# Multiplying the opening gates' two weight chunks as the fifth and sixth units of the mixing stage

### What does this kernel compute?

```python
proj = rms_norm(x, g_mix) @ w_in
qa, ka, va, ra, ga_low, qb, kb, vb = split(proj)
oa = gla_chunked(qa, ka, va, log_a)                # linear attention, 4 heads of 128 values
oa = rms_norm(oa, g_gla_out) * silu(ra)            # ra: the opening gates, 512 columns = chunks C_R, C_R + 1
ob = dilated_mixture(rope(qb), rope(kb), vb)       # 8 heads of 64
x = x + concat(oa, ob) @ w_out
x = x + peer(rms_norm(x, g_peer), ...)             # 128 experts for each token, gathered from HBM
x = x + (p @ w_ple_proj) * sigmoid(rms_norm(x, g_ple) @ w_ple_gate)
```

### What was edited?

The chunks C_R come before C_GV in the list of chunks, and their two products become units 4 and 5. C_R keeps a place of the ring, and C_R + 1 uses tiles of x that are free since the first stage. GpSimd makes the low parts of both. The x_before tiles 6 and 7, which were loaded at that early point, are loaded after unit 5, and tiles 2 and 3 after unit 11 in place of unit 9. The last two units are now those of C_GV + 1. So `outputs(0)` runs ahead of the last unit, and `outputs(1)`, which needs the last unit, behind the first part of the projection; the squares of all four heads follow it. The gates' Silu and their product with g_gla run beside the units. All four output chunks are split ahead of the heads' roots. All four chunks of the projection do their first half ahead of the turn, where three did. The places of later weights change, with the order of three late loads.

```diff
-C_GK, C_KB, C_QB, C_GQ, C_VB, C_GV, C_R, C_OUT, C_WQ, C_PLE, C_GATE, C_END = 0, (1, 3), (2, 4), 5, 6, 8, 10, 12, 16, 24, 25, 29
+C_GK, C_KB, C_QB, C_GQ, C_VB, C_R, C_GV, C_OUT, C_WQ, C_PLE, C_GATE, C_END = 0, (1, 3), (2, 4), 5, 6, 8, 10, 12, 16, 24, 25, 29
...
-    places[C_R + 1] = t[0], t[1]
-    places.update({C_OUT + i: at for i, at in enumerate(((t[2], t[3]), (t[4], ("M", 1)), (("M", 0), ("M", 2)), (t[5], low[1])))})
-    raw = (low[2], high[2], low[0], high[0], own_span, t[0], t[2], t[3])
-    rounded = (high[1], t[1])
+    places[C_R + 1] = t[4], t[5]
+    places.update({C_GV + i: at for i, at in enumerate(((low[2], high[2]), (low[0], high[0])))})
+    places.update({C_OUT + i: at for i, at in enumerate(((low[1], ("M", 0)), (high[1], t[5]), (t[0], ("M", 1)), (t[2], ("M", 2))))})
+    raw = (t[4], t[1], t[3], low[2], high[2], low[0], high[0], low[1])
+    rounded = (own_span, high[1])
     places.update({C_WQ + h: (raw[h], rounded[h % 2]) for h in range(PH)})
-    places[C_PLE] = t[4], low[0]
-    gate = ((t[5], high[0]), (low[1], own_span), (low[2], t[0]), (high[2], high[1]))
+    places[C_PLE] = t[0], t[3]
+    gate = ((t[2], low[2]), (t[5], high[2]), (t[4], low[0]), (t[1], own_span))
...
-        units = [(C_VB + c, t) for ts in ((0, 1), range(2, KT_TILES)) for c in range(2) for t in ts]
+        units = [(C_VB + c, t) for c in range(2) for t in (0, 1)] + [(C_R, OWN), (C_R + 1, OWN)]
+        units += [(C_VB + c, t) for c in range(2) for t in range(2, KT_TILES)]
         KX = len(units)
         units += [("kx", k) for k in range(KD)]
-        units += [(C_GV + c, t) for c in range(2) for t in (OWN, OTHER)] + [(C_R, OWN), (C_R + 1, OWN)]
+        units += [(C_GV + c, t) for c in range(2) for t in (OWN, OTHER)]
...
-        X_ORDER = (*PREFIX[KT_TILES - 2:], *PREFIX[:KT_TILES - 2])
+        X_ORDER = (0, 1, 6, 7, 2, 3)
...
-            for t in PREFIX[KT_TILES - 2:]:
-                load_x_before(t, m["first_done"], NT)
+            W.load(sp, C_R + 1)
             W.load(sp, 4)
             W.load(sp, C_GQ)
             swap_keys(0)
             W.load(sp, C_VB)
             W.load(sp, C_VB + 1)
             swap_keys(1)
+            W.load(sp, C_R)
...
-            W.load(sp, C_GV)
             for t in (0, 1):
                 load_x_before(t, m["unit_done"], units.index((C_VB + 1, 1)) + 1)
+            W.load(sp, C_GV)
+            for t in (6, 7):
+                load_x_before(t, m["unit_done"], units.index((C_R + 1, OWN)) + 1)
             W.load(sp, C_GV + 1)
             for t in (2, 3):
                 load_x_before(t, m["unit_done"], units.index((C_VB + 1, 3)) + 1)
-            for n in (*range(C_R, C_OUT + 4), *range(C_WQ, C_WQ + 5)):
+            for n in range(C_OUT, C_WQ + 5):
...
+            for n in (C_R, C_R + 1):
+                pool.wait_ge(W.hi_done, n)
+                G.tensor_tensor(W.part(n, 1), W.raw(n), W.part(n, 0).bitcast(F32), ALU.subtract).then_inc(m["r_lo"], 1)
...
+            W.hi(act, C_R)
+            W.hi(act, C_R + 1)
...
-                    W.hi(act, C_OUT + 1)
                     W.hi(act, C_OUT + 2)
-                    square_heads()
+                    W.hi(act, C_OUT + 3)
                 if units[u][0] == "kx":
                     kx_part(u - KX)
                 else:
                     copy_unit(u)
                 gate_decays(u)
-                if u in (2, 3):
-                    x_before_hi(X_ORDER[u - 2])
                 if u == 5:
                     keys_hi()
+                if u in (6, 7):
+                    x_before_hi(X_ORDER[u - 6])
+                if u == 7:
                     W.hi(act, C_GV)
-                if u in (6, 7):
-                    x_before_hi(X_ORDER[u - 4])
-                if u == 8:
+                if u in (8, 9):
+                    x_before_hi(X_ORDER[u - 6])
+                if u == 11:
                     W.hi(act, C_GV + 1)
-                if u in (10, 11):
-                    x_before_hi(X_ORDER[u - 6])
-                if u == KX + 2:
-                    W.hi(act, C_R)
+                if u in (12, 13):
+                    x_before_hi(X_ORDER[u - 8])
                 if u == KX + KD:
-                    W.hi(act, C_R + 1)
+                    A(opened, opened, ACT.Silu).then_inc(m["opened"], 1)
+                    W.hi(act, C_OUT)
                 if u == KX + KD + 1:
-                    W.hi(act, C_OUT)
-                if u == KX + KD + 3:
-                    A(o_t[:, 0:1], gT[:, 0:1], ACT.Silu)
-            act.wait_ge(m["unit_copied"], plain[-1])
-            A(opened, opened, ACT.Silu).then_inc(m["opened"], 1)
-            W.hi(act, C_OUT + 3)
+                    W.hi(act, C_OUT + 1)
+            square_heads()
...
-            W.lo(dve, C_GV)
...
-                if u == ATT + 2:
+                if u == ATT + 1:
+                    W.lo(dve, C_GV)
+                if u == ATT + 5:
                     W.lo(dve, C_GV + 1)
-                if u == KX + 3:
-                    W.lo(dve, C_R)
                 if u == KX + KD + 1:
                     copy_state()
-                if u == KX + KD + 2:
-                    W.lo(dve, C_R + 1)
-                if u == KX + KD + 3:
                     W.lo(dve, C_OUT)
+                    dve.wait_ge(m["opened"], 1)
+                    TT(opened, opened, g_gla, ALU.mult).then_inc(m["opened"], 1)
                 if u == ATT + 2 * AH:
-                    W.lo(dve, C_OUT + 1)
-                    W.lo(dve, C_OUT + 2)
+                    for c in range(1, 4):
+                        W.lo(dve, C_OUT + c)
             heads_roots()
-            dve.wait_ge(m["opened"], 1)
-            steps(TT(opened, opened, g_gla, ALU.mult))
+            dve.wait_ge(m["opened"], 2)
             open_heads()
-            W.lo(dve, C_OUT + 3)
...
-                    pe.wait_ge(m["unit_copied"], plain[-1] - 2)
                     pe.wait_ge(m["state_ready"], GH)
+                pe.wait_ge(m["unit_copied"], plain[units.index((C_GV + c, OTHER))])
...
-                if u == ATT + 2 * AH:
+                if u == U - 1:
                     outputs(0)
-                    outputs(1)
...
+                    if C_R <= n < C_GV:
+                        pe.wait_ge(m["r_lo"], n - C_R + 1)
+                    elif units[u - 1][0] != n:
...
-            for c in range(3):
+            for c in range(NC_):
                 project(c, 0, 4)
-                if c == 1:
-                    turn_opened()
+                if c == 0:
+                    outputs(1)
+            turn_opened()
             pe.wait_ge(m["catT_lo"], AP_ + 1)
             for c in range(NC_):
-                project(c, 4 if c < 3 else 0, KD).then_inc(m["out_done"], 1)
+                project(c, 4, KD).then_inc(m["out_done"], 1)
```

More of the change, by code:

```diff
@@ L146, in __init__ @@
         self.left = {}
+        self.first_left = None
     def view(self, place, n, rounded):
@@ L166, in wait_free @@
     def wait_free(self, eng, n, place):
-        before = [m for m in range(n) if place in self.places[m]]
-        if before:
+        before = [m for m in range(n) if place in self.places[m] and m != C_R + 1]
+        if n == C_R + 1:
+            eng.wait_ge(*self.first_left)
+        elif before:
             eng.wait_ge(*self.used[before[-1]])
@@ L181, in wait_landed @@
         place = self.places[n][0]
-        others = (place[0] == "T" or place in FIRST_PLACES) + (place[0] == "T" and place[1] in PREFIX)
+        others = (place[0] == "T" or place in FIRST_PLACES) + (place[0] == "T" and place[1] in PREFIX and n != C_R + 1)
         loads = sum(1 for m in range(1, n + 1) if self.places[m][0] == place) + others
@@ L197, in wait_lo @@
     def wait_lo(self, pe, n):
-        pe.wait_ge(self.lo_done, n)
+        pe.wait_ge(self.lo_done, n if n < C_R else n - 2)
 def inverse_root(nc, steps, v, y, t, half):
@@ L360, in mix_stage @@
                  "cum_ready dq_ready qexp kexp qd_ready kd_ready sufexp kend_ready unit_done unit_copied intra_done "
-                 "attn_zero attn_ready opened kx_done kx_hi kx_lo xb_hi xb_lo kend_hi kend_lo state_done state_ready shared_bank scored topped exped "
+                 "attn_zero attn_ready opened kx_done kx_hi kx_lo xb_hi xb_lo r_lo kend_hi kend_lo state_done state_ready shared_bank scored topped exped "
                  "pT_done pT_ready inv_ready normed mixed o_done o_summed o_ready cat_done catT_hi "
@@ L398, in mix_stage @@
         W.left.update({("T", t): (m["kx_done"], KD if t % 2 else HALF_KD) for t in PREFIX})
+        W.first_left = (m["first_done"], NT)
         W.left.update({("M", 0): (m["kx_done"], KD), **{("M", 1 + i): (m["mixed"], AH) for i in range(3)}})
@@ L476, in sync @@
             sp.dma_start(keys, a["keysT"]).then_inc(s["keys_in"], 16)
-            for n in range(C_WQ + 5, C_GATE + 2):
+            for n in (*range(C_WQ + 5, C_PLE), C_GATE + 1, C_PLE, C_GATE):
                 W.load(sp, n)
@@ L568, in scalar @@
             W.hi(act, C_VB + 1)
```

(23 more changed lines are left out.)

### What does the profiler show before the change?

One profiled execution on the slowest core, in us unless ns is written; L12 is line 12 of the kernel. 1 busy time (PEld: TensorE's weight loads), 2 busy tenths in 40 slices (PEclk: granted clock), 3 DMA queues, 4 the chain that ended last, 5 costly groups with the idle time before them and its releaser, 6 DMA issues.

```text
span 660.9 us, 7089 instructions; the slowest of 8 cores (652.7 to 660.9 us)
## 1 busy us (share of the span) xinstructions
PE 521.0 (79%) x2422; PEld 338.4 (51%) x2422; DVE 402.4 (61%) x892; ACT 297.4 (45%) x638; POOL 204.9 (31%) x165
## 2 busy tenths in 40 slices
PE   8998999999999438768867767777777765875885
PEld 5987899999998314324324324323323332432354
DVE  3647668655478656558557557558558568555555
ACT  4452736654545323444443444443543544535423
POOL 0009522320000323234334234334334343353610
PEclk9999999999999767997998997987998989978779
DMA  8996044135387999999999999999999999999930
GB/s 215 266 341 220 13 165 166 67 128 191 129 319 260 315 333 316 347 344 326 336 330 340 338 343 340 324 340 339 318 347 342 340 340 333 344 338 340 329 139 32
DMA packets 37093, 182.28 MB, mean 276 GB/s; under 512 B 3889, under 2 KB 12482, under 8 KB 17218
## 3 DMA queue, kind: packets, MB, share of 16 engines
q0 software_dynamic: 18752, 134.23, 59.6%
q1 hardware_dynamic: 18306, 47.61, 21.7%
HBM read 180.91 MB, written 0.52 MB: 275 GB/s over the span
## 4 chain that ended last, share of the span: by engine, by line
PE 38%; DMA 33%; DVE 16%; ACT 6%; SPq 4%; issue 2%; POOL 0%; DVEq 0%; ACTq 0%; POOLq 0%
DMA x_rows<-in_experts,x_expert 31%; PE ps L1716 14%; PE ps L974 8%; DVE x_rows L1616 5%; PE ps L983 3%; PE ps L1180 3%; DMA x<-in_x_own 3%; PE ps L1780 2%; SPq L410 2%; DVE big L194 2%; PE ps L1690 1%; DVE w_L L194 1%; PE ps L1267 1%; ACT x_diag L1440 1%; ACT x_weight L1434 1%
## 5 line engine op out<-in xcount | busy, mean ns | idle before, releaser
L1716 PE MATMUL ps<-x_rows,x_diag 128*128 128x512 f32 x508 | 270.5, 666 | 105.2 <-ACT x_diag L1440 104.9
L1616 DVE CUSTOM_DVE_ANT_0 x_rows<-x_rows,xg 128x1024 f32<-128x1024 f32 x128 | 155.9, 1223 | 136.6 <-DMA x_rows<-in_experts,x_expert 135.3
L1396 POOL DMA_INDIRECT x_rows<-in_experts,x_expert x126 | 149.9, 1190 | 253.1 <-PE ps L1716 240.7
L1716 PEld LDWEIGHTS ps<-x_rows,x_diag 128*128 128x128 f32 x508 | 97.6, 210 | 232.3 <-ACT x_diag L1440 151.0
L1431 ACT ACTIVATE x_acts<-x_dots,s_norm 128x1 f32<-128x1 f32 x128 | 37.7, 294 | 216.7 <-DVE x_dots L1616 215.7
L974 PE MATMUL ps<-w_H,big 128*128 128x256 f32 x320 | 60.9, 286 | 0.8 <-ACT m_late_raw L583 0.8
L1440 ACT ACTIVATE x_diag<-s_ident,x_weight 128x128 f32<-128x128 f32 x127 | 51.0, 401 | 4.1
L974 PEld LDWEIGHTS ps<-w_H,big 128*128 128x128 f32 x320 | 50.8, 191 | 1.7 <-ACT m_late_raw L583 1.0
L974 PE MATMUL ps<-w_L,big 128*128 128x256 f32 x160 | 45.3, 283 | 0.0
L1434 ACT ACTIVATE x_weight<-x_gate,x_acts 128x1 f32<-128x1 f32 x128 | 37.7, 295 | 4.2
L194 DVE TENSOR_TENSOR w_L<-w_L_raw,w_H 128x2048 fp32r<-128x2048 f32 x12 | 28.7, 2393 | 10.4 <-ACT w_H L190 10.4
(11 more groups left out here) (323 smaller groups left out, 809.6 us busy)
## 6 DMA issues: line engine op xcount, KB each, us to landing
w_L_raw<-in_w_chunks SPq DMA_DIRECT2D x14, 1024.0 KB, 6.7
big_raw<-in_w_chunks SPq DMA_DIRECT2D x9, 1024.0 KB, 9.7
big_raw<-in_xT SPq DMA_DIRECT2D x8, 512.0 KB, 8.7
big_raw<-in_x_before SPq DMA_DIRECT2D x6, 512.0 KB, 7.6
w_H_raw<-in_w_chunks SPq DMA_DIRECT2D x3, 1024.0 KB, 9.2
x_rows<-in_experts,x_expert POOLq DMA_INDIRECT x126, 13.2
m_late_raw<-in_x_before SPq DMA_DIRECT2D x3, 512.0 KB, 11.6
hT_raw<-in_x_before SPq DMA_DIRECT2D x2, 512.0 KB, 14.0
```

What stands on the lines that cost most here:

```text
L1396: nc.gpsimd.indirect_dma_start(rows[i % RING][:], None, a["experts"], bass.IndirectOffsetOnAxis(ap=expert[:, i:i + 1], axis=0))\
L1616: V.tensor_tensor_reduce(out=u, in0=u, in1=xg[:], scale=1.0, scalar=0.0, op0=ALU.mult, op1=ALU.add, accum_out=dots[:, i:i + 1]).then_inc(m ...
L1716: return mm(ps[:, 4 + half, :], diag[i % DIAG][:], rows[i % RING][:, halves[half]], start=(i == 0), stop=(i == LAST - 1), skip_group_check ...
```

### How long did it take before?

| What | us |
|---|---|
| median of 3 executions (range) | 660.35 (659.64 to 662.1) |
| the profiled execution's own time | 663.13 |
| its span (core 0, the slowest; the cores lie at 652.7 to 660.9) | 660.9 |
| first matmul of unit 4 | 108.83 |
| end of the last unit | 198.25 |
| all wait of TensorE for others from 100 us to the end of the units | 0.8 |
| squares of four heads on ScalarE: outputs ready, end of the last square | 192.29, 194.08 |
| second half of the projection begins | 204.27 |
| last sum of the residual scaled (VectorE) | 212.80 |
| first gather of expert rows begins to land, has landed | 224.22, 240.32 |
| moved by DMA over the whole span | 182.28 MB, mean 276 GB/s |

### What did the forecast say?

TensorE was taken to bound the kernel from 108.8 to 198.3 us; 1.7 us ahead of the kx units plus 2.7 us in the tail made 4.4 us, so 664.0 us, 0.55% slower, range 660.0 to 667.0.

### Faster or slower?

New time over old: 1.0212, so slower.

With the change the kernel takes 675.85 us (median of 4 executions, 674.4 to 676.59), against 661.23 us before: a ratio of 1.0212 (95% interval 1.0186 to 1.0239), 2.1% slower. The profiled execution took 676.59 us with a span of 674.8 us.

The account below looks back on a forecast made before the run.

Parts of the forecast that it names:

- can only help or hurt at hand-overs and in the tail: TensorE's unit stream, 108.8 to 198.3 us: it waits 0.8 us in all, so moving the gates' units forward gains nothing there.
- The wait ahead of the kx units: Before the first kx unit: TensorE stands 1.5 to 2 us for the last tile of x, covered only by a 0.66 us turn.
- The normalisation behind the last unit: Tail: outputs, squares, roots, opening, turning and splitting make 10.9 us from the last unit's end to the projection's second half, before 6.0.
- The stretch behind that: Projection's second half to last scaled residual: VectorE splits two query chunks between the sums; the residual moves 212.8 to 215.5 us.
- Shifts with its start: Expert stage: led by its gathers, it moves the same bytes and only starts later, with no size of its own.

### Why was the prediction wrong?

The forecast was 664.0 us, 0.55% slower, in a range of 660 to 667 us; measured were 675.85 us, 2.1% slower. The direction was right, the size wrong by a factor of almost four.

**The step that failed: that moving the gates' two units forward "can only help or hurt at hand-overs and in the tail".** It counted TensorE's work and took the stream's only wait, 0.8 us, as a sign that nothing could be lost there. But this wait ended at 108.83 us, right ahead of the fifth unit, where TensorE hung on a chain through VectorE, so whatever lengthened that chain was to show. And it left out where the moved chunks' low parts are made. Each of the two is a subtraction of 128 x 2,048 floats on GpSimd, 5.46 and 5.31 us long, and both fall into VectorE's rotation of the keys, which stood in the chain of waits ahead of the fifth unit before the change too. Each holds one VectorE product of 128 x 768 until it has ended: 5.38 and 5.34 us in place of 0.95. From the start of the rotation to the end of the sums' copy it takes 22.84 us in place of 14.00. TensorE stands 9.6 us in place of 0.8, and its granted clock falls to 0.50 within that stand and stays there to about 121 us, which costs about 2 us more. This is the main cause of the loss. With the low parts made by VectorE instead, at 2.3 us each, one of them in an idle stretch of 3.1 us, the ratio to the kernel before fell from 1.0212 to 1.0071: 9.3 us of 14.0 came back. In the kernel before, with one idle GpSimd subtraction and nothing else added, the time rose by 0.93%, 6.1 us, and with two by about 8 us (2.6% in a first comparison, which did not repeat); the stretch of the rotation grew by 4.3 us with one and 8.7 with two.

That VectorE waits here is the rule of the Trainium skill's page "SBUF — State Buffer", section "Who interferes with whom": a VectorE instruction with both inputs in SBUF contends with a GpSimd instruction that reads SBUF; the ports that the two share are locked by one of them, and the order of issue decides which of them waits. The trace agrees on both sides: 5.38 us for the held product, and in the changed kernel 5.46 us for a GpSimd subtraction that began 1.31 us into a VectorE one, against 4.75 us for the single idle one in the kernel before. By this rule the loss could have been foreseen from the diff and the chain.

The kernel before shows it already, on a small scale. Its low parts of x are GpSimd subtractions of 2.41 us, and while the second of them ran, one of six VectorE operations with all inputs in SBUF took 2.60 us in place of 0.47 (shortest, median and longest in ns):

```profile
L828 DVE SCALAR_TENSOR_TENSOR m_k_raw<-m_k_raw,m_stat,hT_raw x6: 471/472/2603, 111.7 to 116.4; 128x256 f32<-128x256 f32 x6
```

With GpSimd idle, in the changed kernel, all six take 0.48. The eight VectorE products just ahead of them have one input in PSUM; they took 1.93 us together beside the first of these subtractions, and 1.93 us in the changed kernel with GpSimd idle. So the operations with one input in PSUM were not held, and one with two inputs in SBUF was.

**The wait ahead of the kx units was right.** The forecast said 1.5 to 2 us, because the last tile of x is rounded after the last value unit and only a turn covers it. TensorE waited 1.6 us there for GpSimd's low part.

**The normalisation behind the last unit was right.** Summed from the rows it was to be 10.9 us from the last unit's end to the projection's second half; 10.86 us were measured, against 6.02 before.

**The stretch behind that was mis-sized.** The forecast let VectorE's splits of two query chunks delay the sums and had the last scaled residual come 8.5 us after the second half began. It took 9.6 us, because ScalarE's high part of the second chunk goes into the place where the second output chunk was loaded and its low part stands, and so had to wait for the second output product. With the last unit's end as the start, the last residual came 3.9 us later than before (4.8 + 1.1, less 2.1 for the outputs moved behind it), where 2.7 were forecast. With this split moved behind the sums the stretch fell by 2.5 us in the trace, but the ratio to the kernel before only from 1.0212 to 1.0191 (1.0122 to 1.0261), which is within the noise.

**What was not forecast: the clock in the first query.** Behind the tail's waits (2.9 us for the scaled residual among them) the granted clock was 0.50 for part of the first query chunk, and its 24 matmuls took 5.17 us against 3.05. This added 2.1 us on core 0.

**"Shifts with its start" was not quite right.** The forecast had the expert stage start later by the sum of the losses and take as long as before. The first gather is issued 17.2 us later on core 0, but the end comes only 13.0 us later. The 4.2 us lie in the first gather's landing, which took 11.88 us in place of 16.08; from there to the end both kernels take 420.6 us on this core. From the first gather's issue to the end of core 0, the hardware queue (columns: packets, MB, share) moved before:

```profile
q1 hardware_dynamic: 1085, 4.30, 3.1%
```

and in the changed kernel:

```profile
q1 hardware_dynamic: 720, 2.62, 1.7%
```

More of the weights had landed before the gathers began. Over the cores the median falls from 4.07 to 2.62 MB, and that stretch from 435.0 to 430.2 us. At about 335 GB/s that this stage moves, 1.45 MB are 4.3 us, close to the 4.8 us of the stretch. That fewer bytes of weights compete with the first gather fits the traces but is argued, as no run changed these bytes alone. It would also explain why the kernel with the gates' low parts on VectorE and the second query chunk's split behind the sums took the same time as the kernel before (1.0000, 0.9950 to 1.0051), although its first gather came 4.7 us later, counted from the sums' copy.

### What carries over to other kernels?

Work given to an idle GpSimd is not free while VectorE runs operations with two inputs in SBUF: where VectorE is in the chain of waits, price each GpSimd operation that reads SBUF at nearly its own length (4.3 us of 4.75 here). Look for it as a long duration of a VectorE operation, not as a wait, and compare each operation with its own kind. A product that is moved to an idle stretch of TensorE brings its conversions along; place these on each engine before the product is called free.

### What did the runs show of the hardware that was not expected?

With two GpSimd subtractions queued back to back, the waiting VectorE product got in between them: the first product ended 0.85 us after the second subtraction had begun, and the next product was held by that one, for 5.34 us. So each GpSimd subtraction held exactly one VectorE operation of the rotation, 4.3 us for each, whether there was one (18.3 us for the stretch, 14.0 with none) or two (22.7). In a stand of TensorE of 9.6 us the granted clock fell to 0.50 (1.2 GHz) and was 0.50 for the first 24 matmuls behind it, which took 5.49 us in place of 3.13; the units up to the opened heads then took about 2 us more.
